# Attention's weight loads, the tail, the history load and 23 transposed tiles in an eight-core encoder kernel

## The chip, the cores and the metric

The kernel runs on the eight cores of one Trainium2 chip. Each core has its own engines: TensorE (PE) for matmuls and transposes, VectorE (DVE), ScalarE (ACT), GpSimd (POOL), SyncE (SP), and 16 DMA engines that move data between DRAM and the core's on-chip memory. The engines run side by side and wait for each other through semaphores. Every core runs the same program on its own data and none talks to another. The metric is the device time of the slowest core, in microseconds (us).

## The reference, cut to what matters

One layer of a streaming encoder, for prompt streams (2048 frames each) and sample streams (32 frames each, with carried states):

```python
def rms_norm(x, g):
    y = xf * lax.rsqrt(jnp.mean(xf * xf, axis=-1, keepdims=True) + EPS)
    return (y * g).astype(x.dtype)

def swiglu(x, w_gate, w_up, w_down):
    return (jax.nn.silu(x @ w_gate) * (x @ w_up)) @ w_down

def encoder_layer(x, conv_buf, s0, mk, mv, lb, w):
    x = x + 0.5 * swiglu(rms_norm(x, w['ffn1_norm']), ...)           # width 2816
    z = rms_norm(x, w['mix_norm']) @ w['w_in']
    c_val, c_gate, hq, hf, hi, hg = jnp.split(z, SPLITS, axis=-1)
    y_conv, new_buf = conv_group(c_val, c_gate, conv_buf, ...)        # causal, 31 taps, 512 channels
    y_hgrn, new_s = hgrn_group(hq, hf, hi, hg, s0, lb, ...)           # 4 heads, gated recurrence
    x = x + jnp.concatenate([y_conv, y_hgrn], axis=-1) @ w['w_out']
    x = x + mem_attend(rms_norm(x, w['xattn_norm']), mk, mv, w['xattn_wq'], w['xattn_wo'])
    x = x + 0.5 * swiglu(rms_norm(x, w['ffn2_norm']), ...)
    return x, new_buf, new_s
```

`mk, mv` are keys and values of 256 memory tokens: for the prompt streams computed here from `rms_norm(mem) @ wk` and `@ wv`, for the sample streams given. A final `rms_norm` gives the output. Model width is 1024.

## The kernel before

Each core takes one prompt stream and two sample streams, 2112 rows of x in 17 tiles of 128 rows (the last has 64). x stays on chip as f32 in `xres`. The tiles form five blocks of tokens, FT: tiles 0 to 3, 4 to 7, 8 to 11, 12 to 14, and 15 with 16. A matmul needs its normed input turned, features on the partitions. A tile gets there in five steps: ScalarE squares and sums it (`square`, L1346), POOL adds epsilon and raises to -1/2 (`rstd_of_rows`, L547 and L550), VectorE multiplies by the scale and the gain into one of two bf16 buffers (`norm_scale` L1730, into `xnb[n % 2]`), PE turns it in eight transposes into one PSUM bank (`norm_T`, L737), and ScalarE copies that to its place (`norm_copy`, L1351). All norms are numbered in one row, n: first feed-forward from NBF1 = 0, memory NBMEM = 17, mixer NBMIX = 19, attention NBATT = 36, second feed-forward NBF2 = 53, final NBFIN = 70 (not turned). VectorE's write of n waits until PE has turned n - 2, PE's transpose of n until the copy of n - 1 is done. The counters are `s_xn` (scaled), `s_xT` (turned), `s_xTc` (copied); a reader of a block waits on `s_xTc`.

The stages run one after the other:

- First feed-forward, `ffn(0)`: six groups of hidden columns (FG) by five blocks, 30 items. For each item PE runs gate and up matmuls (`gate_up`) of item i + 1 before the down matmuls (`down`) of item i; ScalarE takes silu, VectorE the product (`hidden`, into `hT`) and adds the down results onto x (`residual`, L1809). Weights come in on POOL's DMA queue. Between items the memory tokens are normed (two tiles, after items 5 and 6) and their keys and values computed (`kv_step`, from item 7 on). Part of the keys and values is turned by DMA already, by SP (L382).
- Convolution group, `conv`: input projections (`pairs`), then the convolution as matmuls. For the sample streams the 30 old rows (`hist`, 32x512) come from DRAM: POOL clears the buffers (L614), SP loads them (L406), PE turns them (L977) in the first part of the stage. The normed blocks of x are also stored to DRAM (`xnd`) for the next stage.
- HGRN group, `h_slot`, slots u = -7 to 16, one per 128-row tile. The normed blocks come back from DRAM on SP's queue (`xg_load`, L414, into `xgH`); x rows come and go per slot. Slots 14 to 16 also start the queries of attention.
- Attention, `a_slot`, slots a = -1 to 17: scores, softmax, the products, and between them the norms of later tiles of x (ANORM) and the first four norms of the second feed-forward (slots 11 to 14). `wq` and `wo` are its weights, 2 MB each on chip, loaded by POOL.
- Second feed-forward, `ffn(1)`, as the first; during its first group of hidden columns the tiles of the next block are normed and turned (in `gate_up`). At its end, squares (`final_squares`), POOL's root and VectorE's `final_scale` (L1796) give the output, which SP stores per tile.

Every engine's program is one fixed order of instructions; an instruction that waits holds all behind it on its engine. This counts for SP and POOL too, whose DMA issues stand in the order written. The lines of SP's and POOL's order that the change touches:

```python
            e.dma_start(out=cbB[:], in_=cb_d.partition_broadcast(128)).then_inc(l_ch, 16)
            w.wait_ge(s_hz, 2)
            for i in range(2):
                e.dma_start(out=hist[i][2:32, :], in_=st_conv[i]).then_inc(l_ch, 16)
...
            w.wait_ge(s_cvu, 20)
            e.dma_start(out=wq[:], in_=wq_d.rearrange("(k p) f -> p k f", p=128)).then_inc(l_wq, 16)
            e.dma_start(out=wo[:], in_=wo_d.rearrange("(k p) f -> p k f", p=128)).then_inc(l_wo, 16)
```

The functions themselves:

Of the kernel before, what the change touches and what calls it, by code (L numbers as in the profile page):

```python
# [19 lines left out]
NT = 17  # L20
# [30 lines left out]
def build_nc():  # L51
# [44 lines left out]
    with ExitStack() as st:  # L96
# [169 lines left out]

        s_sq = sem("s_sq"); s_mh = sem("s_mh"); s_ms = sem("s_ms"); s_rs = sem("s_rs")
# [73 lines left out]

        def sp(e):
# [23 lines left out]
            e.dma_start(out=xres[0:64, 16, :], in_=x_in[2048:2112, :]).then_inc(l_x[4], 16)  # L366
            w.wait_ge(l_wd[1], 16)
# [5 lines left out]
            gain(NBMEM, n_mem)  # L373
            gain(NBMIX, n_mix)
# [29 lines left out]
            w.wait_ge(s_hz, 2)  # L404
            for i in range(2):
                e.dma_start(out=hist[i][2:32, :], in_=st_conv[i]).then_inc(l_ch, 16)  # L406

            def xg_store(b):
                w.wait_ge(s_xTc, NBMIX + 4 * b + 4)
# [106 lines left out]

            gain(NBF2, n_ffn2)
            gain(NBFIN, n_final)
# [11 lines left out]
        def pool(e):  # L530
# [160 lines left out]
            e.dma_start(out=wq[:], in_=wq_d.rearrange("(k p) f -> p k f", p=128)).then_inc(l_wq, 16)  # L691
            e.dma_start(out=wo[:], in_=wo_d.rearrange("(k p) f -> p k f", p=128)).then_inc(l_wo, 16)
# [36 lines left out]
        def pe(e):  # L729
            w = Waits(e)  # L730

            def norm_T(n, rows=128):
                w.wait_ge(s_idb, 1)
                w.wait_ge(s_xn, n + 1)
                w.wait_ge(s_xTc, n)
# [5 lines left out]
            def kv_step(s):  # L741
                w.wait_ge(s_xTc, NBMIX)
# [14 lines left out]
            def ffn(p):  # L757
# [3 lines left out]
                def gate_up(i):  # L761
# [6 lines left out]
                    if p == 1 or i >= 2:  # L768
                        w.wait_ge(s_xTc, nb + FT[b][-1] + 1)
# [7 lines left out]
                    for fi in range(2 if p == 0 and i < 2 else 0, gf):  # L777
                        u = p * UA + U[i] + fi
# [29 lines left out]
                def down(i):  # L808
# [5 lines left out]
                    w.wait_ge(s_h, p * UA + U[i + 1])  # L814
                    for ti, t in enumerate(FT[b]):
# [17 lines left out]
                def halves(i, fi, h):  # L833
                    u = U[i] + fi
                    c = 256 * h
                    w.wait_ge(s_xTc, nb + 4 * i + 2 * h + 2)
# [1449 lines left out]
```

## Time and profile before

| | us |
|---|---|
| runs of the kernel, median of 3 (lowest, highest) | 1776.22 (1570.72, 1777.92) |
| the profiled execution | 1573.23 |
| its span, first to last instruction of the slowest core, core 3 | 1571.7 |
| spans of the other cores | 1564.0 to 1570.5 |
| PE busy in the span | 1493.9 (95%) |
| VectorE busy | 817.3 (52%) |
| ScalarE busy | 546.5 (35%) |
| POOL busy | 189.9 (12%) |

The profile is of one execution, on its slowest core. Times are microseconds from the span's start. A line of the order of time (the timeline) reads: start, length, engine, line of the kernel, operation, output<-inputs, shape, count, and in brackets the idle time of the engine before it with what ended that. "L737" is a line of the kernel before. `ps_tT` is the PSUM bank of the transposes; a name's buffer number is left out (`sb_xnb` is either of the two). PEclk is the granted clock of TensorE as a share of full speed. A "q" behind an engine marks its DMA queue: the time is that of issuing, not of the transfer.

### The profile page before, as it was taken

Reading aid. Unit: us, or ns where it says so; the run is one execution under the profiler, and the core shown is the slowest. Engines: PE = TensorE matmul, PEld = TensorE weight load, DVE = VectorE, ACT = ScalarE, POOL = GpSimd, SP = SyncE. Lnnn points to the kernel's source line nnn. Section 1 sums busy time; section 2 is a strip of 40 time slices with the busy share of each in tenths; the row PEclk is TensorE's granted clock in tenths of the full one; section 3 lists DMA queues with packets and bytes.
Section 4 is the critical chain, followed back from the end, with each engine's and each line's share of the span. In section 5 each row is a group of like instructions: output and inputs, shape, how many; then the busy total and the mean of one; then the engine's idle time right before and its main releaser. Section 6 shows DMA issues by size and latency. Waiting matters only on the chain.

```text
span 1571.7 us, 26805 instructions; the slowest of 8 cores (1564.0 to 1571.7 us)
## 1 busy us (share of the span) xinstructions
PE 1493.9 (95%) x9396; PEld 787.3 (50%) x9396; DVE 817.3 (52%) x1310; ACT 546.5 (35%) x1079; POOL 189.9 (12%) x309
## 2 busy tenths in 40 slices
PE   7899999999999999988999999988999999999996
PEld 5454454544454556653445444554554545444543
DVE  1453443444456656665777656564543434444457
ACT  3532111111112343565777576565311110111133
POOL 2221000000000121221111121013100000000012
PEclk9999999999999999999999999999999999999998
DMA  9856025336141487236224350047031200450014
GB/s 184 192 103 98 14 42 83 59 73 108 28 68 77 142 170 195 79 81 156 108 94 164 133 147 1 15 55 108 1 68 28 27 14 7 75 81 1 1 57 165
DMA packets 83987, 129.74 MB, mean 83 GB/s; under 512 B 17787, under 2 KB 55547, under 8 KB 82833
## 3 DMA queue, kind: packets, MB, share of 16 engines
q0 software_dynamic: 47248, 52.58, 22.7%
q1 hardware_dynamic: 36609, 75.45, 14.3%
q8 instruction: 79, 1.29, 0.3%
q14 instruction: 51, 0.42, 0.1%
HBM read 143.84 MB, written 34.00 MB: 113 GB/s over the span
## 4 chain that ended last, share of the span: by engine, by line
PE 83%; DVE 5%; DMA 5%; issue 3%; ACT 3%; POOL 1%; SPq 0%; DVEq 0%; POOLq 0%; ACTq 0%
PE ps_ta L785 10%; PE ps_tb L785 9%; PE ps_td L799 9%; PE ps_tc L799 9%; PE ps_tg L828 6%; PE ps_tf L828 6%; PE ps_te L828 6%; PE ps_tT L737 2%; DMA sb_wg_f<-w1g 2%; PE ps_tb L1029 1%; DMA sb_xgH<-xnd 1%; PE ps_ta L1019 1%; PE ps_ta L1242 1%; PE ps_tc L1019 1%; PE ps_tb L1123 1%
## 5 line engine op out<-in xcount | busy, mean ns | idle before, releaser
L1400 ACT ACTIVATE sb_sg_f<-ps_ta 128x512 f32<-128x512 f32 (+2 forms) x110 | 57.4, 522 | 391.0 <-PE ps_ta L785 387.1
L1768 DVE TENSOR_TENSOR sb_hT_f<-sb_sg_f,ps_tc 128x512 bf16<-128x512 f32 (+2 forms) x110 | 65.3, 594 | 227.8 <-PE ps_tc L799 200.2
L1768 DVE TENSOR_TENSOR sb_hT_f<-sb_sg_f,ps_td 128x512 bf16<-128x512 f32 (+2 forms) x110 | 65.3, 593 | 216.9 <-PE ps_td L799 215.9
L785 PE MATMUL ps_ta<-sb_xnT_f,sb_wg_f 128*128 128x512 bf16 (+2 forms) x864 | 171.3, 341 | 2.9 <-DVE sb_xres L2120 1.5
L799 PE MATMUL ps_tc<-sb_xnT_f,sb_wu_f 128*128 128x512 bf16 (+2 forms) x864 | 171.3, 341 | 0.4 <-DVE sb_hT_f L1768 0.4
L785 PE MATMUL ps_tb<-sb_xnT_f,sb_wg_f 128*128 128x512 bf16 (+2 forms) x864 | 171.3, 341 | 0.0
L799 PE MATMUL ps_td<-sb_xnT_f,sb_wu_f 128*128 128x512 bf16 (+2 forms) x864 | 171.3, 341 | 0.0
L1400 ACT ACTIVATE sb_sg_f<-ps_tb 128x512 f32<-128x512 f32 (+2 forms) x110 | 57.3, 521 | 217.3 <-PE ps_tb L785 214.7
L828 PE MATMUL ps_tg<-sb_wd_f,sb_hT_f 128*128 128x512 bf16 x472 | 122.7, 379 | 1.9 <-DVE sb_xres L1809 1.8
L828 PE MATMUL ps_te<-sb_wd_f,sb_hT_f 128*128 128x512 bf16 x468 | 121.9, 379 | 0.9 <-DVE sb_xres L1809 0.5
L828 PE MATMUL ps_tf<-sb_wd_f,sb_hT_f 128*128 128x512 bf16 x468 | 121.8, 379 | 0.8 <-DVE sb_xres L1809 0.5
L785 PEld LDWEIGHTS ps_ta<-sb_xnT_f,sb_wg_f 128*128 128x128 bf16 x864 | 80.9, 98 | 76.6 <-issue 6.3
L799 PEld LDWEIGHTS ps_tc<-sb_xnT_f,sb_wu_f 128*128 128x128 bf16 x864 | 82.0, 98 | 72.2 <-issue 0.6
L799 PEld LDWEIGHTS ps_td<-sb_xnT_f,sb_wu_f 128*128 128x128 bf16 x864 | 81.9, 98 | 70.4
L785 PEld LDWEIGHTS ps_tb<-sb_xnT_f,sb_wg_f 128*128 128x128 bf16 x864 | 81.7, 98 | 70.2
L1730 DVE SCALAR_TENSOR_TENSOR sb_xnb<-sb_xres,sb_rstd,sb_gb 128x1024 bf16<-128x1024 f32 (+1 forms) x68 | 86.8, 1281 | 39.6 <-POOL sb_rstd L550 31.4
L1809 DVE SCALAR_TENSOR_TENSOR sb_xres<-ps_te,sb_xres 128x512 f32<-128x512 f32 (+1 forms) x136 | 93.8, 690 | 22.7 <-PE ps_te L828 10.7
L1809 DVE SCALAR_TENSOR_TENSOR sb_xres<-ps_tf,sb_xres 128x512 f32<-128x512 f32 (+1 forms) x136 | 93.8, 689 | 21.0 <-DVE sb_xres L1809 10.0
L1809 DVE SCALAR_TENSOR_TENSOR sb_xres<-ps_tg,sb_xres 128x512 f32<-128x512 f32 (+1 forms) x136 | 93.7, 689 | 19.9 <-DVE sb_xres L1809 11.1
L1346 ACT ACTIVATE sb_sqj<-sb_xres 128x1024 bf16<-128x1024 f32 (+1 forms) x85 | 89.9, 1057 | 35.5 <-DVE sb_xres L1809 23.2
L547 POOL TENSOR_SCALAR sb_ss<-sb_ss 128x1 f32<-128x1 f32 (+1 forms) x85 | 36.3, 428 | 452.4 <-ACT sb_sqj L1346 451.1
L828 PEld LDWEIGHTS ps_tg<-sb_wd_f,sb_hT_f 128*128 128x128 bf16 x472 | 45.2, 98 | 59.2 <-issue 7.9
(319 smaller groups left out, 1995.3 us busy)
## 6 DMA issues: line engine op xcount, KB each, us to landing
sb_xres<-x1d SPq DMA_DIRECT2D x16, 512.0 KB, 3.4
y_out<-sb_yb SPq DMA_DIRECT2D x16, 512.0 KB, 3.0
x2d<-sb_xres SPq DMA_DIRECT2D x14, 512.0 KB, 2.6
x1d<-sb_xres SPq DMA_DIRECT2D x3, 2048.0 KB, 8.0
sb_xres<-x2d SPq DMA_DIRECT2D x3, 2048.0 KB, 9.7
sb_wd_f<-w1d POOLq DMA_DIRECT2D x5, 1024.0 KB, 11.1
sb_wd_f<-w2d POOLq DMA_DIRECT2D x5, 1024.0 KB, 8.2
sb_xres<-x_in SPq DMA_DIRECT2D x8, 512.0 KB, 12.6
```

The lines of the kernel that those rows point to most:

```text
L547: e.tensor_scalar(out=ss[0:rows, t:t + 1], in0=ss[0:rows, t:t + 1], scalar1=EPS, scalar2=None, op0=ALU.add).then_inc(s_ms, 1)
L737: mm = e.transpose(out=BF[:, k * 128:k * 128 + rows], in_=xnb[n % 2][0:rows, k * 128:(k + 1) * 128], identity=idb[0:rows, 0:rows])
L785: mm = e.matmul(pg[u % 2][:, 0:n], lhsT=wgs[s][:, k, fi * 128:(fi + 1) * 128], rhs=xnT[b][:, k, :], start=(k == 0), stop=(k == KC - 1))
L799: mm = e.matmul(pu[u % 2][:, 0:n], lhsT=wus[s][:, k, fi * 128:(fi + 1) * 128], rhs=xnT[b][:, k, :], start=(k == 0), stop=(k == KC - 1))
L828: mm = e.matmul(pd[d % 3][:, :], lhsT=hT[i % 2][:, fi, ti * 128:ti * 128 + 128], rhs=wds[s][:, fi, dh * 512:(dh + 1) * 512], start=(fi == ...
L1019: mm = e.matmul(bank[0:rows, :], lhsT=lhs, rhs=win[part][:, k, :], start=(k == 0), stop=(k == KC - 1))
L1029: mm = e.matmul(bank[:, :], lhsT=win[part][:, k, h * 128:(h + 1) * 128], rhs=xgH[b % 2][:, k, :], start=(k == 0), stop=(k == KC - 1))
L1346: e.activation(out=sqj[0:rows, :], in_=xres[0:rows, t, :], func=AF.Square, scale=1.0 / 32.0, accum_out=ss[0:rows, t:t + 1]).then_inc(s_sq, 1)
L1400: e.activation(out=sg[u % 2][:, 0:n], in_=pg[u % 2][:, 0:n], func=AF.Silu).then_inc(s_sg, 1)
L1730: e.scalar_tensor_tensor(out=xnb[n % 2][0:rows, :], in0=xres[0:rows, t, :], scalar=rstd[0:rows, t:t + 1], in1=gb[0:rows, :], op0=ALU.mult, ...
L1768: e.tensor_tensor(out=hT[i % 2][:, fi, 0:n], in0=sg[u % 2][:, 0:n], in1=pu[u % 2][:, 0:n], op=ALU.mult).then_inc(s_h, 1)
L1809: e.scalar_tensor_tensor(out=xres[0:rows, t, dh * 512:(dh + 1) * 512], in0=src, scalar=0.5, in1=xres[0:rows, t, dh * 512:(dh + 1) * 512], ...
```

## The change

Five edits, the first two to SP's and POOL's order of transfers:

- `hist` is loaded ahead of the last two stores of x1 and of the conv bias `cbB`, behind the clearing by POOL, and counted on `l_sm` instead of `l_ch`.
- `wq` goes out in POOL's HGRN slot 2 and `wo` in slot 6, instead of both ahead of the HGRN slots.
- 23 tiles (NDMA) are turned by DMA instead of PE and ScalarE: the two of memory, tiles 8, 9, 10, 12 to 16 of attention, tiles 0 to 3 and 8 to 16 of the second feed-forward. SP issues `dma_start_transpose` straight from `xnb` to the tile's place when it is scaled. Landings are counted on two semaphores, `l_nt[n % 2]`; readers wait for the copies by PE and the landings by DMA (`norms_done`), VectorE's scale for the landing of n - 2 where that is turned by DMA (`xnb_free`).
- The gains of the second feed-forward's norm and of the final norm are issued by SP behind these turns.
- The last item's gate and up are split: hidden tiles 0 and 1 before the down of item 28, 2 and 3 after it. `down` waits for each hidden tile by itself. The final squares and scales are spread between: three final scales stand behind the last residual instead of five.

```diff
+        NDMA = {NBMEM, NBMEM + 1}
+        NDMA |= {NBATT + t for t in (8, 9, 10, 12, 13, 14, 15, 16)} | {NBF2 + t for t in (0, 1, 2, 3)}
+        NDMA |= {NBF2 + t for t in range(8, NT)}
+        def by_pe(n):
+            return n - len([m for m in NDMA if m < n])
+        def by_dma(n, par):
+            return 16 * len([m for m in NDMA if m < n and m % 2 == par])
+        def norms_done(w, n):
+            w.wait_ge(s_xTc, by_pe(n))
+            for par in range(2):
+                if by_dma(n, par) > 0:
+                    w.wait_ge(l_nt[par], by_dma(n, par))
+        def xnb_free(w, n):
+            if n >= 2:
+                if n - 2 in NDMA:
+                    w.wait_ge(l_nt[n % 2], by_dma(n - 1, n % 2))
+                else:
+                    w.wait_ge(s_xT, by_pe(n - 1))
...
         def sp(e):
...
+            def norm_turn(n, dst, rows=128):
+                w.wait_ge(s_xn, n + 1)
+                e.dma_start_transpose(out=dst, in_=xnb[n % 2][0:rows, :]).then_inc(l_nt[n % 2], 16)
+            def f_turn(p, t):
+                b = [b for b in range(5) if t in FT[b]][0]
+                lo = (t - FT[b][0]) * 128
+                norm_turn((NBF1, NBF2)[p] + t, ffn_mem[p][0][b][:, :, lo:lo + rows_of(t)], rows_of(t))
...
             gain(NBMEM, n_mem)
+            for mt in range(2):
+                norm_turn(NBMEM + mt, mnT[:, :, mt * 128:(mt + 1) * 128])
             gain(NBMIX, n_mix)
...
+            w.wait_ge(s_hz, 2)
+            for i in range(2):
+                e.dma_start(out=hist[i][2:32, :], in_=st_conv[i]).then_inc(l_sm, 16)
             w.wait_ge(s_xa, XA)
             e.dma_start(out=x1d[1920:2048, :], in_=xres[:, 15, :]).then_inc(t_x1[4], 16)
             e.dma_start(out=x1d[2048:2112, :], in_=xres[0:64, 16, :]).then_inc(t_x1[4], 16)
             w.wait_ge(s_pd, XA)
             e.dma_start(out=cbB[:], in_=cb_d.partition_broadcast(128)).then_inc(l_ch, 16)
-            w.wait_ge(s_hz, 2)
-            for i in range(2):
-                e.dma_start(out=hist[i][2:32, :], in_=st_conv[i]).then_inc(l_ch, 16)
...
+            w.wait_ge(s_grp, made("aq", 7))
+            for t in (8, 9, 10):
+                norm_turn(NBATT + t, xgA[0][:, :, (t - 8) * 128:(t - 7) * 128])
+            w.wait_ge(s_grp, made("aq", 15))
+            for t in range(12, 16):
+                norm_turn(NBATT + t, xgA[1][:, :, (t - 12) * 128:(t - 11) * 128])
+            norm_turn(NBATT + 16, xgAS[:], 64)
             gain(NBF2, n_ffn2)
+            w.wait_ge(s_sc, 24)
+            for t in range(4):
+                f_turn(1, t)
+            w.wait_ge(s_sc, 34)
+            w.wait_ge(s_grp, made("wo", 33))
+            for t in range(8, NT):
+                f_turn(1, t)
             gain(NBFIN, n_final)
...
         def pool(e):
...
             w.wait_ge(s_cvu, 20)
-            e.dma_start(out=wq[:], in_=wq_d.rearrange("(k p) f -> p k f", p=128)).then_inc(l_wq, 16)
-            e.dma_start(out=wo[:], in_=wo_d.rearrange("(k p) f -> p k f", p=128)).then_inc(l_wo, 16)
...
                 if u + 5 <= 16:
                     egl_copy(u + 5)
+                if u == 2:
+                    e.dma_start(out=wq[:], in_=wq_d.rearrange("(k p) f -> p k f", p=128)).then_inc(l_wq, 16)
+                if u == 6:
+                    e.dma_start(out=wo[:], in_=wo_d.rearrange("(k p) f -> p k f", p=128)).then_inc(l_wo, 16)
...
             def norm_T(n, rows=128):
+                if n in NDMA:
+                    return
...
                     w.wait_ge(l_wd[s], 16 * (3 * p + gi // 2 + 1))
-                    w.wait_ge(s_h, p * UA + U[i + 1])
+                    if p == 0 or i < NI - 1:
+                        w.wait_ge(s_h, p * UA + U[i + 1])
...
                             for fi in range(gf):
+                                w.wait_ge(s_h, p * UA + U[i] + fi + 1)
...
                 for i in range(NI):
+                    if p == 1 and i == NI - 2:
+                        gate_up(i + 1, (0, 1))
+                        down(i)
+                        gate_up(i + 1, (2, 3))
+                        continue
...
             def norm_copy(n, dst, rows=128):
-                w.wait_ge(s_xT, n + 1)
+                if n in NDMA:
+                    return
+                w.wait_ge(s_xT, by_pe(n + 1))
...
+                        if p == 1 and i == NI - 1 and fi in (1, 2):
+                            final_squares(i - 1, (0, 1) if fi == 1 else (2,))
...
                 rows = rows_of(t)
                 w.wait_ge(s_rs, n + 1)
                 w.wait_ge(l_gb, 16 * gains)
-                w.wait_ge(s_xT, n - 1)
+                xnb_free(w, n)
...
-                        if p == 1 and i >= 27:
+                        if p == 1 and i >= 27 and (i < NI - 1 or fi < 2):
                             final_scale(i - 2, fi)
+                        if p == 1 and i == NI - 1 and fi >= 2:
+                            final_scale(i - 1, fi - 2)
...
+                        if p == 1 and i == NI - 2 and t > FT[b][0]:
+                            final_scale(i - 1, t - FT[b][0] + 1)
...
-                    for i in (NI - 2, NI - 1):
-                        for k in range(4):
-                            final_scale(i, k)
+                    final_scale(NI - 2, 2)
+                    final_scale(NI - 1, 0)
+                    final_scale(NI - 1, 1)
```

## Rows read from the trace of the kernel before

**Rows 1.** Head of the page.

```profile
span 1571.7 us, 26805 instructions; the slowest of 8 cores (1564.0 to 1571.7 us)
```

**Rows 2.** Busy times in two stretches; columns: stretch, length, engines (count), PEclk, DMA share, GB/s.

```profile
545.00:570.00 25.00, 21.34 (x122) 10.68 (x120) 11.32 (x13) 12.61 (x20) 3.55 (x8) 0.86 1.03 183
700.00:740.00 40.00, 32.69 (x194) 15.21 (x194) 21.82 (x38) 23.99 (x56) 3.32 (x8) 0.91 0.83 175
```

**Rows 3.** Timeline of PE, behind the first feed-forward.

```profile
560.66 1.03 PE L977 MATMUL ps_tg<-sb_idf,sb_hist 32*128 32x32 f32 x8 [3.66 <-DMA sb_hist<-st_conv]
561.63 3.59 PE L912 MATMUL ps_ta<-sb_xgC,sb_wincv 128*128 128x512 bf16 x8
```

**Rows 4.** Timeline of SP's queue, the same stretch.

```profile
545.11 1.59 SPq L406 DMA_DIRECT2D sb_hist<-st_conv  x2
```

**Rows 5.** Timeline of POOL, the same stretch.

```profile
541.30 0.98 POOL L614 MEMSET sb_hist<- 32x512 f32 x2 [2.37 <-PE ps_tf L820]
```

**Rows 6.** Timeline of PE on core 6, the same stretch.

```profile
556.63 1.89 PE L912 MATMUL ps_ta<-sb_xgC,sb_wincv 128*128 128x512 bf16 x8 [0.85 <-ACT sb_xgC L1351]
```

**Rows 7.** Timeline of PE, before the HGRN slots.

```profile
731.28 3.57 PE L1029 MATMUL ps_tb<-sb_xgH,sb_xres 128*128 128x512 bf16 x8 [6.59 <-DMA sb_xgH<-xnd]
734.65 2.83 PE L1029 MATMUL ps_tc<-sb_xgH,sb_xres 128*128 128x512 bf16 x8
```

**Rows 8.** DMA issues: transfer, queue, kind, count, KB each, median us to landing.

```profile
sb_xgH<-xnd SPq DMA_DIRECT2D x4, 1024.0 KB, 6.8
...
sb_wkv<-wk POOLq DMA_DIRECT2D x1, 2048.0 KB, 18.7
...
sb_wq<-wq POOLq DMA_DIRECT2D x1, 2048.0 KB, 24.0
...
sb_ktst<-sb_kb SPq DMA_TRANSPOSE x2, 17.4
```

**Rows 9.** Timeline of SP's queue, three stretches.

```profile
259.29 2.03 SPq L382 DMA_TRANSPOSE sb_ktst<-sb_kb  x1
...
710.78 0.34 SPq L414 DMA_DIRECT2D sb_xgH<-xnd  x1
...
773.03 0.38 SPq L414 DMA_DIRECT2D sb_xgH<-xnd  x1
```

**Rows 10.** Timeline of POOL, HGRN.

```profile
745.15 0.19 POOL L668 COPY sb_egl<-sb_eg 128x8 f32<-128x8 f32 x1 [4.29 <-ACT sb_eg L1528]
```

**Rows 11.** Busy times in a stretch of the first feed-forward; columns as in group 2.

```profile
276.00:278.00 2.00, 2.00 (x11) 0.93 (x10) 1.46 (x3) 0.00 (x0) 0.00 (x0) 1.00 0.97 118
```

**Rows 12.** Chain of waits that ended last: start, us, engine, tile, line, count.

```profile
567.33 0.45 PE ps_tT L737 x8
```

**Rows 13.** Timeline of PE, attention and second feed-forward.

```profile
947.18 0.61 PE L737 MATMUL ps_tT<-sb_idb,sb_xnb 128*128 128x128 bf16 x8 [1.56 <-DVE sb_xnb L1730]
...
958.36 0.61 PE L737 MATMUL ps_tT<-sb_idb,sb_xnb 128*128 128x128 bf16 x8 [1.91 <-DVE sb_xnb L1730]
...
1112.52 1.89 PE L785 MATMUL ps_ta<-sb_xnT_f,sb_wg_f 128*128 128x512 bf16 x8
```

**Rows 14.** Timeline of VectorE, attention and second feed-forward.

```profile
938.23 1.28 DVE L1730 SCALAR_TENSOR_TENSOR sb_xnb<-sb_xres,sb_rstd,sb_gb 128x1024 bf16<-128x1024 f32 x1 [0.40 <-POOL sb_rstd L550]
...
951.20 1.28 DVE L1730 SCALAR_TENSOR_TENSOR sb_xnb<-sb_xres,sb_rstd,sb_gb 128x1024 bf16<-128x1024 f32 x1 [0.68 <-POOL sb_rstd L550]
...
1094.95 1.28 DVE L1730 SCALAR_TENSOR_TENSOR sb_xnb<-sb_xres,sb_rstd,sb_gb 128x1024 bf16<-128x1024 f32 x1 [0.53 <-POOL sb_rstd L550]
...
1099.46 1.28 DVE L1730 SCALAR_TENSOR_TENSOR sb_xnb<-sb_xres,sb_rstd,sb_gb 128x1024 bf16<-128x1024 f32 x1 [0.37 <-POOL sb_rstd L550]
```

**Rows 15.** Timelines of PE, VectorE and POOL, the tail.

```profile
1557.85 1.05 PE L820 MATMUL ps_tf<-sb_wd_f,sb_hT_f 128*64 128x512 bf16 x8
...
1566.92 1.28 DVE L1796 SCALAR_TENSOR_TENSOR sb_yb<-sb_xres,sb_rstd,sb_gb 64x1024 f32<-64x1024 f32 x1 [0.59 <-POOL sb_rstd L550]
...
1560.24 3.91 POOL L547 TENSOR_SCALAR sb_ss<-sb_ss 128x1 f32<-128x1 f32 x1 [0.79 <-ACT sb_sqj L1346]
```

More of the change, by code:

```diff
@@ L265, in build_nc @@
         t_cvo = sem("t_cvo"); t_x2 = sem("t_x2"); t_S = sem("t_S"); t_y = [sem(f"t_y{i}") for i in range(4)]
+        l_nt = [sem("l_nt0"), sem("l_nt1")]
         s_sq = sem("s_sq"); s_mh = sem("s_mh"); s_ms = sem("s_ms"); s_rs = sem("s_rs")
@@ L403, in sp @@
             e.dma_start(out=cbB[:], in_=cb_d.partition_broadcast(128)).then_inc(l_ch, 16)
[L404 to L406 removed]
             def xg_store(b):
[L409 removed]
+                norms_done(w, NBMIX + 4 * b + 4)
                 e.dma_start(out=xnd[b], in_=xgC[b % 2][:]).then_inc(t_xg[b % 2], 16)
@@ L732, in norm_T @@
             def norm_T(n, rows=128):
+                if n in NDMA:
+                    return
                 w.wait_ge(s_idb, 1)
                 w.wait_ge(s_xn, n + 1)
-                w.wait_ge(s_xTc, n)
+                w.wait_ge(s_xTc, by_pe(n))
                 for k in range(KC):
@@ L741, in kv_step @@
             def kv_step(s):
-                w.wait_ge(s_xTc, NBMIX)
+                norms_done(w, NBMIX)
                 w.wait_ge(s_kve, s)
@@ L759, in ffn, with gate_up @@
                 nb = (NBF1, NBF2)[p]
-                def gate_up(i):
+                def gate_up(i, only=(0, 1, 2, 3)):
                     gi, b = ITEMS[i]
@@ L768, in gate_up @@
                     if p == 1 or i >= 2:
-                        w.wait_ge(s_xTc, nb + FT[b][-1] + 1)
+                        norms_done(w, nb + FT[b][-1] + 1)
                     if p == 0 and i == 1:
@@ L777, in gate_up @@
                     for fi in range(2 if p == 0 and i < 2 else 0, gf):
+                        if fi not in only:
+                            continue
                         u = p * UA + U[i] + fi
@@ L835, in halves @@
                     c = 256 * h
-                    w.wait_ge(s_xTc, nb + 4 * i + 2 * h + 2)
+                    norms_done(w, nb + 4 * i + 2 * h + 2)
                     w.wait_ge(l_wga, 16)
@@ L869, in ffn @@
                 for i in range(NI):
+                    if p == 1 and i == NI - 2:
+                        gate_up(i + 1, (0, 1))
+                        down(i)
+                        gate_up(i + 1, (2, 3))
+                        continue
                     if i + 1 < NI:
@@ L900, in pairs @@
                 xg = xgC[b % 2] if b < 4 else xgS
-                w.wait_ge(s_xTc, NBMIX + min(NT, 4 * b + 4))
+                norms_done(w, NBMIX + min(NT, 4 * b + 4))
                 w.wait_ge(l_winc, 32)
@@ L971, in conv @@
                     else:
-                        w.wait_ge(l_ch, 48)
+                        w.wait_ge(l_sm, 96)
                         w.wait_ge(l_idf, 16)
@@ L1031, in h_head @@
                 else:
-                    w.wait_ge(s_xTc, NBMIX + NT)
+                    norms_done(w, NBMIX + NT)
                     for hh in range(4):
@@ L1094, in h_yT @@
                 w.wait_ge(s_hTc, u)
-                w.wait_ge(s_xTc, norms)
+                w.wait_ge(s_xTc, by_pe(norms))
                 for h in range(4):
@@ L1120, in attn_q @@
                 w.wait_ge(l_wq, 16)
-                w.wait_ge(s_xTc, NBATT + min(NT, 4 * b + 4))
+                norms_done(w, NBATT + min(NT, 4 * b + 4))
                 for k in range(KC):
@@ L1196, in p_T @@
                 w.wait_ge(s_Pn, a + 1)
-                w.wait_ge(s_xTc, norms)
+                w.wait_ge(s_xTc, by_pe(norms))
                 w.wait_ge(s_PTc, a)
@@ L1266, in a_slot @@
                 if len(nn) > 0:
-                    if 0 <= a <= 16:
+                    if 0 <= a <= 16 and nn[0] not in NDMA:
                         w.wait_ge(s_PTc, a + 1)
@@ L1433, in ffn @@
                             square(NBMIX + t, t)
-                    if p == 1 and i > 25:
+                    if p == 1 and 25 < i < NI - 1:
                         final_squares(i - 1)
@@ L1437, in ffn, with final_squares @@
                     final_squares(NI - 1)
-            def final_squares(i):
+            def final_squares(i, only=(0, 1, 2, 3)):
                 for k, t in enumerate(FT[ITEMS[i][1]]):
+                    if k not in only:
+                        continue
                     w.wait_ge(s_xa, XA + DN[i] + 2 * k + 2)
@@ L1756, in ffn, with hidden @@
                         scale(t)
-                def hidden(i):
+                def hidden(i, only=(0, 1, 2, 3)):
                     gi, b = ITEMS[i]
@@ L1762, in hidden @@
                     for fi in range(FG[gi][1]):
+                        if fi not in only:
+                            continue
                         u = p * UA + U[i] + fi
@@ L1782, in hidden @@
                         w.wait_ge(l_gb, 32)
-                        w.wait_ge(s_xT, n - 1)
+                        xnb_free(w, n)
                         e.scalar_tensor_tensor(out=xnb[n % 2][:], in0=memt[:, mt, :], scalar=mrs[:, mt:mt + 1], in1=gb[:],
@@ L1814, in ffn @@
                 for i in range(NI):
+                    if p == 1 and i == NI - 2:
+                        hidden(i + 1, (0, 1))
+                        residual(i)
+                        hidden(i + 1, (2, 3))
+                        continue
                     if i + 1 < NI:
@@ L1867, in conv_evict @@
                 bank = (B5, B6)[k % 2]
-                w.wait_ge(l_ch, 48)
+                w.wait_ge(l_ch, 16)
                 w.wait_ge(s_cvu, k + 1)
```

## The prediction

> **What bounds the kernel now.** I read the head of the page first, for the sum to start from: the profiled core spans 1571.7 us [rows 1], and the profiled execution took 1573.23 us with 1.5 us around that span. I sum against this execution. It lies within 0.2% of the lowest run shown (1570.72) and 11% under the median of the three (1776.22); the trace shows nothing of what made the longer two, so the forecast is for an execution like the profiled one. A change of this kernel under about 2% can hardly be told from none.
>
> Then the busy times by stretch. TensorE is busy nearly everywhere, so there are two ways to gain: take work off PE, or close a hole. The two stretches with the largest holes besides the start and the end are in [rows 2]. In 545 to 570 us PE was busy 21.34 of 25 us at a mean granted clock of 0.86, in 700 to 740 us 32.69 of 40 us at 0.91. A hole there costs twice: the idle time, and then matmuls at the lower of the two levels, 1.2 GHz.
>
> PE's order of time shows what ends each hole. The first ends with the arrival of the conv history from DRAM: 3.66 us idle, then eight matmuls of 3.59 us [rows 3], where the same eight take 1.89 us on a core that hardly waited [rows 6]. The second ends with the arrival of a block of the normed input for HGRN: 6.59 us idle, then 3.57 and 2.83 us [rows 7].
>
> **The change part by part: history first.** Before, SP issued the history loads at 545.11 us [rows 4], behind two stores of x1 and the conv bias. Now they wait only for the memsets on POOL, which end at 542.3 us [rows 5], and stand ahead of those three transfers: some 3 us earlier in the queue, with two stores and a broadcast less in front. PE wanted them at 557.0 (560.66 less 3.66). I take it that they land before that; the nearest row for a hole without them is core 6, where the next wait is 0.85 us for a ScalarE copy and the clock stays up [rows 6]. Gain: 3.66 - 0.85 + (3.59 - 1.89) = 4.5 us. Lower bound 2.8 (they come 1.7 us before the others and the clock falls all the same), upper 4.9 (the following group too ran slower). What is pushed back by SP's 1.59 us of issuing [rows 4] is the tail of x1 and the bias, which nobody asks for until the conv units some 25 us on.
>
> **wq and wo in HGRN's slots.** Before, POOL issued both ahead of HGRN, and the block load issued by SP at 710.78 us [rows 9] ran beside them: it needed until 731.2, 20 us, where the median of the four such loads is 6.8 [rows 8]. Now wq goes out behind the copy that POOL made at 745.15 us [rows 10] and wo four slots later. So the block load has the engines nearly alone, lands near 718 and is there when PE wants it at 724.7. Gain: 6.59 + (3.57 - 1.89) + (2.83 - 1.89) = 9.2 us. What wq meets next is the last block load, at 773.03 us [rows 9]: 745.15 + 24.0 [rows 8] = 769, so wq is through. Slot by slot it runs beside one store and one reload of x rows, whose result is used two slots later; that covers them. POOL's issuing delays only its own next slot, where it has been idle. The queries first use wq in slot 14 and the value products wo after slot 16, twelve and ten slots on. Bounds: nothing gained, if the block stays late for another reason, to 9.2.
>
> **23 tiles turned by DMA.** Each takes eight transposes from PE, 0.45 us [rows 12], and a copy from ScalarE. 23 x 0.45 = 10.4, less 0.2 for the two half tiles: 10.1 us, all in stretches where PE sets the pace (memory 2, attention 8, second feed-forward's first block 4, its later blocks 9). The transpose of tile 9 also waited 1.56 us for its scale [rows 13]; that wait leaves PE. A like wait of 1.91 us before tile 11 stays, because tile 11 stays on PE. Sum 11.7 us.
>
> What is added is a wait on VectorE: a scale may write one of two buffers only when the turn two tiles back has landed, and behind it in VectorE's queue stand the residual additions, maxima and products whose banks PE waits for. So the price is the landing of one turn. The trace has two, issued together: 2.03 us for SP to issue the first [rows 9], 17.4 us to landing [rows 8]. They ran beside a weight load of 18.7 us [rows 8]; at its end, in 276 to 278 us, 118 GB/s moved [rows 11], about one tile of 256 KB in 2.2 us. I take 5 us for a turn with free engines (2.03 issue, 2.2 data, the rest for start and end), because most of the turns have no weight load beside them; bounds 4.2 and 17.4.
>
> With 5 us: attention's tile 8 is scaled by 939.5, lands 944.5, and tile 10's scale, which needs that buffer, stood at 951.20 [rows 14] and comes 2.5 us earlier now: covered by 4 us. Tile 10 lands at 955, before tile 11 is ready by PE (958.36 [rows 13], less 2.5). Later tiles follow one slot of PE work apart, over 8 us: covered. In the second feed-forward, tile 8 is scaled from 1094.95 and lands at 1101.2; tile 10's scale stood at 1099.46 [rows 14] and now waits 1.8 us, tile 11's ends at 1104.8 and lands at 1110. PE begins that block at 1112.52 [rows 13], four transposes earlier now: 1110.7. It just fits, and this is the tightest place. The memory tiles have some 40 us. On SP's queue the gains for the second feed-forward and the final norm now come behind turns, but both wait for scales of the same tiles; the stores of the results come after all turns.
>
> By the Trainium skill ("VectorE: DVE Perf Modes", "The three transpose paths") a 128x128 bf16 transpose takes 1309 ns by DMA against 390 ns on TensorE. By that page of the Trainium skill a tile of eight would be an estimated 10.5 us, and the sum would end at rival two below. The stretch in [rows 11] speaks for less; no run here shows a turn alone.
>
> **The tail.** PE ends at 1558.9 and the span 12.8 us later [rows 1, 15]. Behind the last residual stood five final scales; POOL's small step for tile 15 took 3.91 us beneath three of them [rows 15]. Now three stand there, so POOL is held by one scale of 1.28 us: 2.6 us less. Against this, two of the scales now stand between residuals that PE's last groups wait for, and PE's end comes about 1.4 us later in my walk through the new order. Gain 1.2 us; bounds a loss of 1.5 and a gain of 4.
>
> **Sum.** 4.5 + 9.2 + 11.7 + 1.2 = 26.6 us; 1573.2 - 26.6 = 1546.6, so 1546 us, 1.7% under the profiled execution.
>
> **Rivals.** One: more goes than I count. If the 1.91 us before tile 11 go too (VectorE reaches its scale sooner) and the tail gains 4 rather than 1.2, that is 4.7 us more: 1541 us and below, just past 2%. For it: ScalarE loses 23 copies. Against it: tile 11's scale still stands behind a normalization.
>
> Two: a turn takes 9.5 us, half of what the pair took. Attention then loses about 2 us at block 2. In the second feed-forward tile 10's scale waits until 1105.7, the residuals behind it hold PE some 4 us, tile 11 lands near 1119, another 4, and the next block loses 6 in the same way: 16 us in all, 1562 us.
>
> Three, the other side: a turn takes 17.4 us even with free engines, because the queue's work and not the neighbour set it. Then attention's tile 10 waits until 957 (8 us) and block 2 until 976 (10 more), and three later tiles lose 1 each; the second feed-forward loses 24, 22 and 8 us at its three later blocks. 75 us given back: 1622 us, slower by 3%. Between 16 us lost at 9.5 and 75 at 17.4, the gain of 26.6 is eaten at about 11 us a turn. Against it stands [rows 11].
>
> Four: the moved weights don't close HGRN's hole, or wq meets another transfer there: 9.2 back, 1555 us. Against it: the two loads were all that POOL had in flight beside the block.
>
> **How the numbers follow.** Forecast 0.53 (its own range 1541 to 1551, from the bounds of tail, history and the tight place), one 0.25, two 0.09, three 0.05, four 0.08. The time is the likeliest's, 1546. The range from 1537 to 1563 holds the forecast, four, two at its price and most of one; three and the far ends of one and two are left out, some 2 in 10. Faster by over 2% is under 1541.8: all of one and a tenth of the forecast, 0.30; slower by over 2% is three, 0.05; the rest, 0.65, is within.
>
> **What the profile after would show.** History: no wait of PE for it, and the clock up in the stretch after the first feed-forward; else a wait at the same matmuls. HGRN: block load in about 7 us, no wait at its projections; wq landing before the last block load goes out. Turns: landing near 5 us, VectorE's scales waiting at most 2 us for them, PE without transposes for those tiles; wrong if PE waits at the first group of a block for a DMA, or VectorE for one at a scale. Tail: three scales behind the last residual and POOL's steps under 2 us. The forecast falls most easily through the turns' landing beside other transfers, and through the tail.

## The result, and the profile after

The profiled execution of the changed kernel took 1548.3 us (span 1546.8); another one took 1547.09. The ratio to the kernel before is 0.9851, 95% interval [0.9822, 0.9879]: 1.5% less, which is within 2%. The medians over all four executions of each kernel (1605.01 against 1673.5) hold executions in which one half of the chip ran at a lower clock; the ratios, and the ranges of executions given below, leave those out. The forecast was 1546 for an execution like the profiled one; the median over all four lies outside its range of 1537 to 1563.

The head of the page of the changed kernel, then the two stretches of [rows 2]:

```profile
span 1546.8 us, 26410 instructions; the slowest of 8 cores (1542.8 to 1546.8 us)
...
545.00:570.00 25.00, 24.15 (x154) 12.65 (x153) 13.87 (x16) 15.28 (x24) 3.53 (x8) 1.00 1.07 194
700.00:740.00 40.00, 39.48 (x259) 19.31 (x258) 27.00 (x49) 29.82 (x71) 6.63 (x12) 1.00 0.33 84
```

Both large holes of PE are gone, and the granted clock is 1.00 in both stretches, against 0.86 and 0.91. The rows that answer to [rows 3, 6, 7], from PE's timeline:

```profile
554.57 0.68 PE L1040 MATMUL ps_tg<-sb_idf,sb_hist 32*128 32x32 f32 x8
...
556.09 1.89 PE L975 MATMUL ps_ta<-sb_xgC,sb_wincv 128*128 128x512 bf16 x8 [0.85 <-ACT sb_xgC L1416]
...
603.14 0.38 PE L1006 MATMUL ps_tf<-sb_toep,sb_ubuf 128*128 128x128 bf16 x4 [0.97 <-issue]
...
719.85 1.89 PE L1092 MATMUL ps_tb<-sb_xgH,sb_xres 128*128 128x512 bf16 x8
721.57 1.89 PE L1092 MATMUL ps_tc<-sb_xgH,sb_xres 128*128 128x512 bf16 x8
```

The history and HGRN's block are there when PE wants them. The third row is new: a wait in the conv units for which the profile names no releaser. The DMA issues, for [rows 8]:

```profile
sb_xgH<-xnd SPq DMA_DIRECT2D x4, 1024.0 KB, 7.4
...
sb_wq<-wq POOLq DMA_DIRECT2D x1, 2048.0 KB, 21.6
...
sb_xnT_f<-sb_xnb SPq DMA_TRANSPOSE x13, 3.0
...
sb_xgA<-sb_xnb SPq DMA_TRANSPOSE x7, 3.0
...
sb_mnT<-sb_xnb SPq DMA_TRANSPOSE x2, 3.4
sb_ktst<-sb_kb SPq DMA_TRANSPOSE x2, 17.6
```

A turn lands in 3.0 us; the old pair beside its weight load still needs 17.6. By stretch, the view of SP's turn line gives these landings (least, median, most): attention's eight tiles, then tiles 0 to 3 of the second feed-forward, then its tiles 8 to 16.

```profile
DMA to landing us min/median/max: 2.6/3.0/3.1
...
DMA to landing us min/median/max: 3.0/6.6/11.8
...
DMA to landing us min/median/max: 2.6/3.0/3.2
```

Only tiles 0 to 3 run beside loads of weights (POOL issued four of them from 1006.70 us on), and only there is a turn slow.

Where did the time come from? Both kernels run the same instructions of PE in nearly the same order, so the lead of the one over the other can be read at each common instruction. The lead gained in us, on core 3, the slowest before, and on the mean of the eight cores, worked out from the two timelines:

```
                                             forecast   core 3                  mean of the 8 cores
first feed-forward, ahead of memory tiles      -        1.8                      0.4 (by core -1.5 to 2.4)
its memory tiles                               0.9      0.9                      0.9
first conv projection to first HGRN matmul     4.5      1.4 (93.7 -> 92.3 us)   -1.0 (90.5 -> 91.5 us)
from there to HGRN's slots                     -        1.2 (4.12 -> 5.29)       1.0
HGRN                                           9.2      9.3 (5.29 -> 14.58)      9.3
attention, with 4 tiles of feed-forward 2      6.9      6.5 (14.58 -> 21.11)     6.1
second feed-forward                            3.9      3.9 (21.11 -> 25.05)     4.3
end                                            1.2      1.3 (25.05 -> 26.3)      0.9
sum                                           26.6     26.3                     22.0
```

One term stands out. The conv stage gained 1.4 us on core 3, and over the eight cores it grew by 1.0 us. About as much came back right behind it, with no term in the prediction: on core 3 PE's last wait for VectorE's conv results (`sb_yh`) fell from 2.60 to 1.71 us. The 1.8 us at the start are not the change's: no edit acts ahead of the memory tiles, and by core the start runs from 1.5 us later to 2.4 earlier.

### The profile page after: what moved, and what is told of

It is laid out like the page before. It is cut to its first block, busy times and chain, and to the rows that moved or that the text cites. A ratio compares the mean times of both kernels' runs of the same rounds, so it can differ in the third digit from the quotient of the medians.

```text
span 1546.8 us, 26410 instructions; the slowest of 8 cores (1542.8 to 1546.8 us)
## 1 busy us (share of the span) xinstructions
PE 1482.1 (96%) x9212; PEld 778.3 (50%) x9212; DVE 815.6 (53%) x1310; ACT 524.9 (34%) x1056; POOL 194.5 (13%) x309
## 4 chain that ended last, share of the span: by engine, by line
PE 84%; DVE 5%; issue 3%; ACT 3%; DMA 3%; POOL 1%; SPq 1%; DVEq 0%; POOLq 0%; ACTq 0%
PE ps_ta L841 10%; PE ps_tb L841 10%; PE ps_tc L855 9%; PE ps_td L855 9%; PE ps_tf L886 6%; PE ps_tg L886 6%; PE ps_te L886 6%; DMA sb_wg_f<-w1g 1%; PE ps_ta L1082 1%; PE ps_tb L1305 1%; PE ps_ta L1305 1%; PE ps_tb L1186 1%; PE ps_tc L1186 1%; PE ps_tc L1092 1%; PE ps_tb L1092 1%
## 5 line engine op out<-in xcount | busy, mean ns | idle before, releaser
L1884 DVE SCALAR_TENSOR_TENSOR sb_xres<-ps_te,sb_xres 128x512 f32<-128x512 f32 (+1 forms) x136 | 93.8, 690 | 21.8 <-DVE sb_xres L1884 10.8
L1884 DVE SCALAR_TENSOR_TENSOR sb_xres<-ps_tf,sb_xres 128x512 f32<-128x512 f32 (+1 forms) x136 | 93.8, 689 | 20.7 <-PE ps_tf L886 10.1
```

The source lines that it names most:

```text
L1884: e.scalar_tensor_tensor(out=xres[0:rows, t, dh * 512:(dh + 1) * 512], in0=src, scalar=0.5, in1=xres[0:rows, t, dh * 512:(dh + 1) * 512], ...
```

## The experiments

Each is the changed kernel but for its edit. Where tiles are taken off the list NDMA, SP's `norm_turn` skips them. Every ratio is to the kernel before on the same chip, whose medians were 1571.1 to 1572.2 us.

**History put back (e1).**

```diff
-            w.wait_ge(s_hz, 2)
-            for i in range(2):
-                e.dma_start(out=hist[i][2:32, :], in_=st_conv[i]).then_inc(l_sm, 16)
             w.wait_ge(s_xa, XA)
...
             e.dma_start(out=cbB[:], in_=cb_d.partition_broadcast(128)).then_inc(l_ch, 16)
+            w.wait_ge(s_hz, 2)
+            for i in range(2):
+                e.dma_start(out=hist[i][2:32, :], in_=st_conv[i]).then_inc(l_sm, 16)
```

> The changed kernel (1547 to 1548 us) with the history loads back behind the two x1 stores and the conv bias. Theory A, the prediction's term: the early load is worth its 4.5 us on the slowest core, so this takes 1552 us, and the matmul groups behind it run at the lower clock level again. Theory B: the hole only hid the next chain (the 16 strided copies into ubuf that SP issues, the halo copy, the root and the scale behind it); with the old order PE waits 0 to 3.7 us for the history, by core, and from there to the first HGRN matmul no core is later than now: stage of 88 to 94 us from the first conv projection to the first HGRN matmul against 90.0 to 92.4 now, and a time of 1547 to 1550 us.

Measured: 1549.26 us, ratio 0.9857 [0.9844, 0.9870]. PE reached the history 0 to 1.7 us later than with the early load, by core, and the stage took 89.2 to 93.1 us, mean 91.3, like the changed kernel's 91.5. Theory A falls: in the changed kernel (0.9851) the edit is worth almost nothing.

**Weights put back (e2).**

```diff
             w.wait_ge(s_cvu, 20)
+            e.dma_start(out=wq[:], ...).then_inc(l_wq, 16)
+            e.dma_start(out=wo[:], ...).then_inc(l_wo, 16)
...
-                if u == 2:
-                    e.dma_start(out=wq[:], ...).then_inc(l_wq, 16)
-                if u == 6:
-                    e.dma_start(out=wo[:], ...).then_inc(l_wo, 16)
```

> The changed kernel with both attention weights issued ahead of HGRN again. Theory A, the prediction's term: the wait for the second block of HGRN's input comes back with 6 to 8.6 us and two slower groups of matmuls (together 2.6 us), so 1556 to 1557 us. Theory B: in the changed kernel the block was in time for another reason (the earlier stages are some 4 us ahead, so the load starts earlier against the same weights): then at most 3 us come back, 1550 us.

Measured: median 1560.19 us, ratio 0.9953 [0.9921, 0.9985]; the interval is wide because three of the twelve executions took 1575 to 1580 us. PE waits for the block on all eight cores, 5.7 to 8.8 us. PE's timeline of the slowest core:

```profile
731.35 3.57 PE L1090 MATMUL ps_tb<-sb_xgH,sb_xres 128*128 128x512 bf16 x8 [7.84 <-DMA sb_xgH<-xnd]
734.72 2.36 PE L1090 MATMUL ps_tc<-sb_xgH,sb_xres 128*128 128x512 bf16 x8
```

The hole of [rows 7] is back with its slower groups: 7.84 + (3.57 - 1.89) + (2.36 - 1.89) = 10.0 us. Theory A, if anything too low (1556 to 1557 us).

**No turn by DMA (e3).**

```diff
-        NDMA = {NBMEM, NBMEM + 1}
-        NDMA |= {NBATT + t for t in (8, 9, 10, 12, 13, 14, 15, 16)} | {NBF2 + t for t in (0, 1, 2, 3)}
-        NDMA |= {NBF2 + t for t in range(8, NT)}
+        NDMA = set()
```

> The changed kernel with no tile turned by DMA: all 85 turned tiles' transposes on PE as before. Theory A: each of the 23 costs PE its 0.45 us and the 1.56 us wait in attention returns, 11 to 12 us in all: 1559 us, split 0.9 in memory, about 6.5 in attention, about 4 in the second feed-forward. Theory B: ScalarE's 23 copies of 1.0 us and the waits for them were the true saving; then more than 12 us come back, and waits of PE for ScalarE's copies appear in attention that the kernel before did not have.

Measured: ratio 0.9902 [0.9888, 0.9917], executions 1555.6 to 1557.9 us: some 7 to 8 us slower than the changed kernel, less than A's 11 to 12. The missing part turned up in a stage without any turn: the conv stage took 89.2 us (mean) where the changed kernel took 91.5, and the nameless wait was there on one core of eight, where the changed kernel has one in this stage on all eight (on seven in the conv units). With the memory tiles back on PE, 16 transposes more stand in PE's program ahead of that stage.

**Old end (e4).** The split of the last item, of its squares and of its scales undone.

```diff
-                    if p == 1 and i == NI - 2:
-                        gate_up(i + 1, (0, 1))
-                        down(i)
-                        gate_up(i + 1, (2, 3))
-                        continue
...
-                    final_scale(NI - 2, 2)
-                    final_scale(NI - 1, 0)
-                    final_scale(NI - 1, 1)
+                    for i in (NI - 2, NI - 1):
+                        for k in range(4):
+                            final_scale(i, k)
```

> The changed kernel with the old order of its end: last item's hidden tiles together, five final scales behind the last residual. Theory A: 1.2 us more, from PE's end to the end of the span 12.8 instead of 10.4 us, PE's end 1.2 us earlier. Theory B: the waits of PE between the residuals (2.6 us in its last twelve groups) eat all of it: no change within 0.3 us, with the same two numbers moved by equal amounts.

Measured: ratio 0.9858 [0.9845, 0.9871]; the time can't tell 1.2 us. The profiles can: from PE's last matmul to the end of the span all eight cores take 12.8 us here and 10.4 in the changed kernel. There PE waits 2.6 us in its last groups, here 1.3 (the slowest core of each):

```profile
1526.71 1.02 PE L886 MATMUL ps_tg<-sb_wd_f,sb_hT_f 128*128 128x512 bf16 x4 [1.37 <-DVE sb_xres L1884]
...
1529.10 1.02 PE L886 MATMUL ps_tf<-sb_wd_f,sb_hT_f 128*128 128x512 bf16 x4 [0.51 <-DVE sb_xres L1884]
...
1534.13 0.38 PE L886 MATMUL ps_tg<-sb_wd_f,sb_hT_f 128*128 128x512 bf16 x1 [0.72 <-DVE sb_hT_f L1839]
```

(PE's timeline of the changed kernel.) So 2.4 gained, 1.3 given back, 1.1 net: theory A. The 2.4 came the way the prediction said. POOL's step for tile 15, 3.91 us beneath three scales in [rows 15] and again here, takes 1.37 beneath one in the changed kernel:

```profile
1537.84 1.37 POOL L597 TENSOR_SCALAR sb_ss<-sb_ss 128x1 f32<-128x1 f32 x1 [3.50 <-ACT sb_sqj L1409]
```

**A new theory.** e1 and e3 gave theory C: removing 16 transposes from PE's program moved the point at which PE's next instructions are fetched, and the fetch comes too late in the conv units. DMA packets of 16 KB on a queue of kind "instruction" stand in the trace, taken here for PE's; in the changed kernel one lands 1.2 to 1.7 us before PE resumes, on each of the seven cores that wait in the conv units. Four of them, worked out from the trace (us):

```
core   packet landed   PE resumed   its wait
 0         574.14         575.81      2.47
 3         601.58         602.88      1.49
 4         597.72         599.02      1.96
 7         599.70         600.94      1.19
```

The next four runs shared a chip. **Reference (e0)**: the changed kernel as it is.

> The changed kernel itself, as the reference on the same chip as the next three: 1547 to 1549 us; from the first conv projection to the first HGRN matmul 90 to 92.5 us on its cores, with a wait of PE for nothing that the profile names ("issue") of 1 to 2.5 us in the conv units of most cores.

**Memory tiles on PE (e5).**

```diff
-        NDMA = {NBMEM, NBMEM + 1}
-        NDMA |= {NBATT + t for t in (8, 9, 10, 12, 13, 14, 15, 16)} | {NBF2 + t for t in (0, 1, 2, 3)}
+        NDMA = {NBATT + t for t in (8, 9, 10, 12, 13, 14, 15, 16)} | {NBF2 + t for t in (0, 1, 2, 3)}
```

> The changed kernel with the two memory tiles turned by PE again, 21 tiles by DMA. Theory C: taking 16 transposes out of PE's program ahead of the conv stage moved the point at which its next 16 KB of instructions are fetched, and the fetch now comes too late in the conv units. Then the "issue" wait there goes away on most cores, the stage from the first conv projection to the first HGRN matmul shrinks by 1.5 to 2.5 us to about 89.2, the 0.9 us of the transposes come back, and the time is 1546 to 1548 us in spite of more work on PE. Theory A: the transposes are worth their 0.9 us and the stage doesn't change: 1549 us.

**16 matmuls more at the start (e6).**

```diff
                     norm_T(nb + 1)
+                    warm(8)
                     for fi in range(2):
                         halves(0, fi, 0)
                     norm_T(nb + 2)
                     norm_T(nb + 3)
+                    warm(8)
```

> The changed kernel, and 16 more warm-up matmuls (8 and 8) in two holes of PE within its first 30 us, so that the program's later instructions stand where they stood with the memory tiles on PE. Theory C (late fetch by position): "issue" waits in the conv units go, that stage is about 89.2 us, the memory tiles' 0.9 us stay gained: 1545.5 to 1547 us. Theory A (position doesn't matter; the waits come from transfers of this stage): stage and time as in the changed kernel, 1547 to 1549 us.

**The same, history put back (e7).** The edits of e6 and e1 together.

> The same 16 matmuls, and the history loads back behind the two x1 stores and the conv bias: what the history edit is worth by itself. Prediction's term: 4.5 us on the slowest core, so 1550 us or more. Theory B (another chain of the conv stage takes over): PE waits 0 to 3.7 us for the history by core, but the stage ends at most 1 us later on average, its worst core 1 to 3.5 us later: 1546 to 1549 us.

And, on another chip, as the reverse of e6, **16 warm-up matmuls fewer, memory tiles on PE (e11)**: e5 with

```diff
-        WARM = (120, 40)
+        WARM = (104, 40)
```

> The kernel with the memory tiles on PE (1546.4 us), and 16 warm-up matmuls fewer at its start, so that PE's later instructions stand where they stand in the changed kernel, with no turn by DMA ahead of the conv stage. Theory C (late fetch by position): the "issue" wait of 1 to 2.5 us in the conv units is back on most cores, from the first conv projection to the first HGRN matmul 90 to 92 us instead of 88.3, time 1547.5 to 1549 us. Against it (the turns of the memory tiles do it in some other way): no such wait, 88 to 89 us, 1545.5 to 1546.5 us.

Measured (stage: first conv projection to first HGRN matmul, from PE's timeline; waits: cores whose PE waits over 0.6 us for nothing named in the conv units):

```
kernel              ratio [95%]               executions, us     stage mean, worst   waits
before              1                         1568.3 to 1573.5     90.5, 93.7        1 of 8
changed (e0)        0.9856 [0.9842, 0.9871]   1548.1 to 1549.2     90.8, 92.7        6 of 8
e5 memory on PE     0.9841 [0.9828, 0.9854]   1545.4 to 1546.8     88.3, 88.7        0
e6 16 more          0.9833 [0.9820, 0.9846]   1544.1 to 1545.7     88.8, 89.8        0
e7 16 more, hist    0.9851 [0.9838, 0.9864]   1546.5 to 1548.4     89.4, 91.4        0
e11 16 fewer        0.9865 [0.9852, 0.9879]   1548.0 to 1551.0     90.8, 92.5        6 of 8
```

The list of PE's waits in the conv stage, core 3 of e0, and of e11 on its slowest core:

```profile
PE ps_tf L1006 <- issue: 2.5, 1, 2.5
```

```profile
PE ps_tf L1007 <- issue: 2.4, 1, 2.4
```

In e5 and e6 no such row stands in the conv units of any core. Theory C holds: 16 matmuls more or fewer a long way ahead, with or without turns of the memory tiles, switch the wait off and on. All the runs here say the same: in the six kernels with the shorter program (the changed one, e0, e1, e2, e4, e11) 41 of 48 cores have this wait, in the seven with the longer one (e3, e5 to e10) 2 of 56. The first such packet to land after 585 us tells the same, counted from the first conv projection: 60.1 to 63.2 us in the changed kernel, 54.8 to 59.1 in e6, and in e0 61.4 to 62.2 on the six cores that wait and 59.8 on the two that don't. What is shown is the position in the program; why the fetch is late at one position and not at the other was not tried. e5 does more work on PE than the changed kernel and is 0.0015 x 1571.6 = 2.4 us faster. e6 keeps the transposes' gain as well and is the fastest kernel here, 0.9833 against 0.9856, or 3.6 us; the stage's mean is 2.1 us shorter. Between e6 and e7, the history edit is worth 0.0018 x 1571.6 = 2.8 us; the stage's mean differs by 0.6 us, its worst core by 1.6. In all three pairs the intervals overlap a little and the executions don't.

The Trainium skill ("Runtime: NRT & Kernel Launch", "Instruction fetch mechanics") says that instructions are fetched in blocks of 16 KB and that crossing into the next is mostly hidden. The packets are 16 KB here too, but in this stage the crossing cost up to 2.5 us.

**More tiles by DMA (e8).** From here on each is e6 with an edit: tiles 4 to 7 of the second feed-forward too.

```diff
-        NDMA |= {NBF2 + t for t in range(8, NT)}
+        NDMA |= {NBF2 + t for t in range(4, NT)}
...
-            for t in range(8, NT):
+            for t in range(4, NT):
                 f_turn(1, t)
```

> The kernel with 16 more warm-up matmuls (1545.6 us), and tiles 4 to 7 of the second feed-forward turned by DMA too. They are scaled when the weights of the next hidden group load. Theory A (what else moves sets a turn's landing): these turns take 6 to 12 us like those of tiles 0 to 3, against 3 us without neighbours; VectorE's scales of tiles 6 and 7 wait, PE waits in its turn, and the 1.8 us of transposes are lost again and more: 1546 to 1552 us. Theory B (a turn takes 3 us anyway): 1544 us.

Measured: ratio 0.9947 [0.9932, 0.9962], executions 1561.4 to 1562.8 us, 17 us more than e6, well past theory A's estimate. Landings of tiles 4 to 7 from the view of SP's turn line, then VectorE's scale of tile 6 and PE's first group of the next block in their timelines:

```profile
DMA to landing us min/median/max: 3.0/10.0/17.1
...
1075.00 1.28 DVE L1801 SCALAR_TENSOR_TENSOR sb_xnb<-sb_xres,sb_rstd,sb_gb 128x1024 bf16<-128x1024 f32 x1 [14.45 <-DMA sb_xnT_f<-sb_xnb]
...
1081.99 3.57 PE L841 MATMUL ps_ta<-sb_xnT_f,sb_wg_f 128*128 128x512 bf16 x8 [17.82 <-DMA sb_xnT_f<-sb_xnb]
```

This is the chain of the prediction's rivals two and three: a late landing, the scale that waits for it, the block that waits for both. They charged it to every turn; here it comes only beside weights, and it stays away from the changed kernel because tiles 4 to 7 were left on PE.

**Attention's tile 11 by DMA (e9).**

```diff
-        NDMA |= {NBATT + t for t in (8, 9, 10, 12, 13, 14, 15, 16)} | {NBF2 + t for t in (0, 1, 2, 3)}
+        NDMA |= {NBATT + t for t in (8, 9, 10, 11, 12, 13, 14, 15, 16)} | {NBF2 + t for t in (0, 1, 2, 3)}
...
-            for t in (8, 9, 10):
+            for t in (8, 9, 10, 11):
```

> The kernel with 16 more warm-up matmuls (1545.6 us), and attention's tile 11 turned by DMA as well. PE's wait of 2.3 us for its scale and 0.45 us of transposes leave PE. Theory A (the wait moves): the queries of the next block need the tile, the turn takes 3 us behind the same scale, so PE waits as long at those matmuls, for a DMA: 1545 to 1546 us. Theory B (the scores in between cover it): 2.7 us gained, 1543 us.

Measured: 0.9855 [0.9840, 0.9870], executions 1547.2 to 1548.4 us: some 3 us slower than e6, and slower than either theory. PE's timeline:

```profile
941.97 3.57 PE L1188 MATMUL ps_ta<-sb_xgA,sb_wq 128*128 128x512 bf16 x8 [4.50 <-DMA sb_xgA<-sb_xnb]
```

The wait moves, as theory A said, but grows from 2.25 us to 4.50, and eight matmuls at the lower clock level follow (3.57 us for 1.89).

**wq alone ahead of HGRN (e10).**

```diff
             w.wait_ge(s_cvu, 20)
+            e.dma_start(out=wq[:], ...).then_inc(l_wq, 16)
...
-                if u == 2:
-                    e.dma_start(out=wq[:], ...).then_inc(l_wq, 16)
```

> The kernel with 16 more warm-up matmuls (1545.6 us), with wq alone issued ahead of HGRN again and wo in slot 6. Theory A (the two loads queue behind each other, so only the first runs beside the block load): the wait of 6 to 8 us at HGRN's second block is back in full, 1555 to 1557 us. Theory B (the wait goes with the amount loaded): half of it, 3 to 4 us, 1549 to 1551 us.

Measured: 0.9845 [0.9832, 0.9858], executions 1545.0 to 1547.6 us, not told apart from e6, and no wait for the block on any core. Both theories fall. POOL's and SP's order, here and then in the kernel before:

```profile
684.70 0.99 POOL L741 DMA_DIRECT2D sb_wq<-wq  x1
...
705.16 0.34 SPq L450 DMA_DIRECT2D sb_xgH<-xnd  x1
```

```profile
690.37 0.99 POOL L691 DMA_DIRECT2D sb_wq<-wq  x1
691.36 0.89 POOL L692 DMA_DIRECT2D sb_wo<-wo  x1
```

Here wq landed 23.5 us after its issue, at 708.2, and the block, with no other weights in flight from there on, 7.6 us after its own. In the kernel before, wo's 2 MB came right behind wq's, and the block ran beside them. So the block is late when a second load follows the first; wq alone holds nothing up, and moving wo is enough. wo alone ahead of HGRN was not run.

## Why the prediction was right and where it was not

**HGRN's hole: right.** 9.2 forecast, 9.3 on core 3, 10.0 by the rows of e2. The prediction charged both weights; e10 shows that wq alone costs nothing, and that it takes the second load behind it.

**The turns' price: right in kind, too high in size.** 5 us were taken, 3.0 measured where nothing else moves, 3.0 to 11.8 beside weights. The prediction's tight place, VectorE's scales in the second feed-forward, came out with waits of 0.6 us at most for turns on the profiled core and 0.9 on any, where 1.8 were expected. Rival three, a queue that is slow by itself, is excluded by the 3.0 us. By the Trainium skill ("VectorE: DVE Perf Modes", "The three transpose paths") a tile would have been an estimated 10.5 us; the measurement decides against it here.

**The turns' gain: right for 21 tiles, wrong for two.** e3 and e6, which both lack the nameless wait, differ by (0.9902 - 0.9833) x 1571.6 = 10.8 us, where the prediction had 11.7. The step that failed is "10.1 us, all in stretches where PE sets the pace" for the memory tiles. They saved their 0.9 us where they stood (0.9 on the mean of the cores), and the 16 transposes that they took out of PE's program cost some 3 us over 400 us later (e0 against e6: 3.6; e0 against e5: 2.4 and the 0.9 that e5 gives up). Nothing in the trace before showed this: there the fetch was in time on all cores but one (0.7 us).

**Tile 11: right.** Its wait stayed, 2.25 us for 1.91; e9 shows that turning it by DMA makes the wait longer.

**History: wrong in what the closed hole is worth.** This step failed too: the prediction took the whole hole, 4.5 us, as gain, looked at what the early load pushes back ("nobody asks for" it for some 25 us), and did not look at what PE meets behind the hole. The hole did close on every core, and core 3's lead rose by 5.3 us there (2.73 to 7.99). By the first HGRN matmul 3.9 of these were lost again, 1.5 of them in the nameless wait; cores 1, 5 and 6, which had hardly waited, had nothing to gain and only lost. That the late instructions took most of it is shown: with them the edit is worth almost nothing (e1), with the instructions in time 2.8 us (e6, e7). That this is the prediction's lower bound is chance: the bound was for a clock that falls all the same, and the clock stayed at 1.00. Other new waits stand in the stage, 0.7 to 0.9 us for VectorE's eviction on four cores and up to 0.9 for the copies into ubuf on two; e0, the same kernel, has none of them, and what brings them was not tested.

**The end: right**, 1.2 forecast, 1.1 by the two waits and the two distances behind PE's end; 2.6 less behind PE and 1.4 more ahead were expected, 2.4 and 1.3 came.

**The sum.** 26.6 forecast; 26.3 on core 3, where the earlier start (1.8) and the stretch behind the first HGRN matmul (1.2) made up for the 3.1 us of the history that didn't come. That agreement is luck: the mean of the cores gained 22.0, the slowest core's span 24.9, since core 6, which had never waited for the history, is now the last. And the base of the sum failed: the prediction took 1573.2, one execution's time ("the forecast is for an execution like the profiled one"), and its range left no room for others, so the median of 1605.01 lies 42 us beyond it.

## What to carry to other kernels

Removing instructions from a bound engine also moves every later instruction in its program: after such an edit, look for waits that have no releaser in stages the edit never touched, and try a few harmless instructions more in a hole of that engine. A DMA turn was cheap here only where no weights were in flight (3.0 us against up to 17.1), so pick the tiles by the transfers beside them, not by how many transposes they save. A closed hole is worth what the next chain allows: read the whole stage on all cores, not the wait alone.

## What was not expected of the hardware

16 of PE's matmuls, 570 us ahead, decided whether PE waited 0.7 to 2.5 us for instructions on most cores (e6 and e0, e11 and e5). A turn of 256 KB took 3.0 us with no weights in flight and up to 17.1 beside weight loads (e8), nearly six times as much. And the load that stood ahead of the history before, the conv bias copied to 128 partitions, differs by core: its packets of 2 KB took 239 to 390 ns on the mean on the five cores where PE waited over 2 us for the history, and 106 to 123 on the three where it hardly waited (worked out from the trace before). That the one caused the other was not tried.
